# A two-block network's delta rule: the level products of the block inversion on 64 columns instead of 128

## Chip, core and metric

The kernel runs on one core of a Trainium2 chip. The metric is the device time of one execution in microseconds (us); the profile is of one further execution of the same program. A core has a matrix engine (TensorE, PE in the profile; its weight loads are listed as PEld), a vector engine (VectorE, DVE), a scalar engine (ScalarE, ACT), GpSimd (POOL) and SyncE (SP), which follow instruction streams of their own and wait for one another on semaphores.

## What is computed

The network has a first block (attention, a gated linear recurrence, two feed-forward parts) and a second block whose mixer has a gated delta rule and a retention. All data are float32. Only the delta rule is touched. Per direction (forward, backward) and head it computes, chunk by chunk:

```python
G = jnp.cumsum(gc, axis=-1)
decay = jnp.where(incl, jnp.exp(jnp.where(incl, diff, 0.0)), 0.0)
kb = kc * bc[..., None]
A = jnp.where(strict, jnp.einsum('nbhid,nbhjd->nbhij', kb, kc) * decay, 0.0)
rhs = jnp.concatenate([vc * bc[..., None], kb * jnp.exp(G)[..., None]], axis=-1)
sol = lax.linalg.triangular_solve(A + jnp.eye(CHUNK, dtype=A.dtype), rhs,
                                  left_side=True, lower=True, unit_diagonal=True)
u, w = sol[..., :dv], sol[..., dv:]
...
v_new = u_c - jnp.einsum('bhck,bhkv->bhcv', w_c, S)
o = jnp.einsum('bhck,bhkv->bhcv', q_c, S) + jnp.einsum('bhij,bhjv->bhiv', qk_c, v_new)
S = gl * S + jnp.einsum('bhck,bhcv->bhkv', k_c, v_new)
```

## The kernel before

The sequence of the second block has 512 tokens, four chunks of 128 (`TT2`); four heads (`H4`) and two directions (`DIRS`, the index d). Instead of solving the triangular system the kernel inverts I + A. The 16x16 blocks on the diagonal are inverted by DVE alone (`invert_blocks`), pass through DRAM and come back as `inverse_rows`; three levels (`LEVELS`, the index l) then join blocks of 16, 32 and 64 into blocks of 32, 64 and 128.

All engines' instructions are written out by hand, in loops over `step` (0 to 3, one chunk of each direction a step). A step goes as follows.

- DVE expands the block inverses into a block-diagonal 128x128 matrix X for each head (`expand`, L1482; for step 0 at the start of the loop, behind the retention's last `output_part`, L1428; for later steps at the end of the step before). PE transposes it (L1911), ACT copies the result to XT (L1109). In steps 2 and 3 PE also does 16 records of `decay_transposed` (L1858).
- Level l, for each d: PE multiplies `Am[d]` with XT into bank 4d (L1925, semaphore `Y`); DVE multiplies the bank with the level's mask into Yt (L1554, `Y_out`). The mask is nonzero only where the row lies in one block of a pair and the column in the other, so half of Yt's columns are always zero. Then PE computes X'Yt into bank 4d+1 (L1932) and, but for the last level, Yt'X into bank 4d+2 (L1934), and signals `Z`; DVE subtracts these from XT (L1572) and X (L1574) and signals `X_out`, for which PE waits ahead of the next level's first product of that direction.
- Between the masks and the subtractions DVE does other work of the step: in level 0 the right-hand sides Rv and Rk (L1560 to L1563), in some levels a part of the retention's norm or of the output gate (`beside`: L1512 to L1516, L1528 to L1530, L1536), in steps 2 and 3 the decay masks (L1569). In the last level of steps 2 and 3 PE does the products of q and k (L1929) ahead of X'Yt.
- Behind the last level PE computes wT (L1940), vnew (L1946 to L1952), from step 2 on the outputs, and the state update dS (L1965), with ACT's copies between (L1123, L1126).

Each product goes through `mm` (L204), so PE's records all stand under L205; `heads` issues four of them, one a head, into one bank of 512 columns. One f32 product leaves two records of PE and two of PEld. The arena is one large on-chip buffer in which the regions are laid out by hand.

Of the kernel before, what the change touches and what calls it, by code (L numbers as in the profile page):

```python
# [13 lines left out]
P = 128  # L14
# [104 lines left out]
def build_program(nc, A, out):  # L119
    ctx = ExitStack()  # L120
    with ctx:
# [5 lines left out]
        def S_(name):  # L127
            if name not in sems:
                sems[name] = ctx.enter_context(nc.semaphore(name))
            return sems[name]  # L130
# [515 lines left out]
        St, kdec, ET = free[12:14], free[14:16], free[16:18]  # L646
        left = [region(o + 512 * i, H4, P) for o, m in ((20224, 4), (18176, 4), (6144, 4), (5120, 2)) for i in range(m)]
        X, XT, Yt, Rk, Rv, wT, vnew = (left[2 * i:2 * i + 2] for i in range(7))
        tmpr = region(29728, H4, P)
        rsq = region(8704, 32)  # L650
        sqk = region(26656, 3072)
# [37 lines left out]
        def B4(b):  # L689
            return ps[:, b, :].rearrange("p (h d) -> p h d", h=H4)  # L690
# [462 lines left out]
        def _(dve):  # L1153
# [388 lines left out]

            for step in range(STEPS):
                if step == 0:
                    dve.wait_ge(S_("inverse_rows_in"), 16 * 2 * NB)
                    for d in DIRS:
                        expand(step, d)

                if step:
                    dve.wait_ge(S_("vnew"), 2 * step)  # L1550
                for l in range(LEVELS):
                    for d in DIRS:
                        dve.wait_ge(S_("Y"), level(step, l, d))
                        v.tensor_tensor(Yt[d], B4(4 * d), bh(lvl[:, d * LEVELS + l, :]), ALU.mult).then_inc(S_("Y_out"), 1)  # L1554
                    if l == 0:

                        for d in DIRS:
                            t = TILE_OF[d][step]
                            bt = beta[:, t, 4 * d:4 * d + 4]
                            v.tensor_tensor(small[:, 176 + 4 * d:180 + 4 * d], bt, EX[:, C_GE if d else C_LE, t, 4 * d:4 * d + 4], ALU.mult).then_inc(S_("beg"), 1)  # L1560
                            v.tensor_tensor(Rv[d], v_t[:, t, :, :], bc(bt), ALU.mult)
                            dve.wait_ge(S_("beg"), nth(step, d))
                            v.tensor_tensor(Rk[d], kn[:, t, :, :], bc(small[:, 176 + 4 * d:180 + 4 * d]), ALU.mult).then_inc(S_("R"), 1)  # L1563
                    if (step, l) in beside:
                        beside[step, l]()
                    if l == 1 and step >= 2:
                        for d in DIRS:
                            dve.wait_ge(S_("decay"), 2 * TT2 + 2 + later(step, d))
                            v.tensor_tensor(ET[d], ET[d], bh(cst[:, C_GE if d else C_LE, :]), ALU.mult).then_inc(S_("ET"), 1)  # L1569
                    for d in DIRS:  # L1570
                        dve.wait_ge(S_("Z"), level(step, l, d))
                        last = v.tensor_tensor(XT[d], XT[d], B4(4 * d + 1), ALU.subtract)  # L1572
                        if l < LEVELS - 1:
                            last = v.tensor_tensor(X[d], X[d], B4(4 * d + 2), ALU.subtract)  # L1574
                        last.then_inc(S_("X_out"), 1)
                if step < 3:
                    for d in DIRS:
                        expand(step + 1, d)
                if step >= 2:

                    for d in DIRS:
                        dve.wait_ge(S_("ET"), later(step, d))
                        dve.wait_ge(S_("qk"), later(step, d))
                        v.tensor_tensor(ET[d], B4(4 * d + 2), ET[d], ALU.mult).then_inc(S_("Pm"), 1)
                if step < 3:
                    for d in DIRS:
                        dve.wait_ge(S_("dS"), nth(step, d))
                        update_state(St[d], 0, step, d, 4 * d + 3, S_("state"))
                if step >= 2:
                    for d in DIRS:  # L1590
                        dve.wait_ge(S_("o"), later(step, d))
                        output_part(0, step, d, 4 * d, 4 * d + 2)
# [34 lines left out]
        def _(pe):  # L1627
# [216 lines left out]
            def heads(bank, left_of, right_of, start=True, stop=True):  # L1844
# [2 lines left out]
                    last = mm(ps[:, bank, h * P:(h + 1) * P], left_of[:, h, :], right_of[:, h, :], start, stop)  # L1847
                return last

            def tile(a, t):  # L1850
                return a[:, :, t * P:(t + 1) * P]

# [50 lines left out]
            for step in range(STEPS):  # L1903

                pe.wait_ge(S_("o_out"), 4 + max(step - 2, 0) * 2)
                if step:
                    pe.wait_ge(S_("vnew_out"), 2 * step)
                for d in DIRS:
                    pe.wait_ge(S_("X_in"), nth(step, d))
                    for h in range(H4):  # L1910
                        last = nc.tensor.transpose(ps[:, 4 * d, h * P:(h + 1) * P], X[d][:, h, :], ident)  # L1911
                    last.then_inc(S_("X_turned"), 1)
                if step >= 2:
                    for d in DIRS:
                        pe.wait_ge(S_("gS"), 2 * TT2 + 2 + later(step, d))
                        pe.wait_ge(S_("state"), nth(step - 1, d))
                        decay_transposed(d, 4 * d + 3)
                for l in range(LEVELS):
                    for d in DIRS:
                        t = TILE_OF[d][step]  # L1920
                        if l:
                            pe.wait_ge(S_("X_out"), level(step, l - 1, d))
                        else:
                            pe.wait_ge(S_("XT_in"), nth(step, d))
                        heads(4 * d, Am[4 * d + t], XT[d]).then_inc(S_("Y"), 1)  # L1925
                    if l == LEVELS - 1 and step >= 2:
                        for d in DIRS:
                            t = TILE_OF[d][step]
                            heads(4 * d + 2, tile(kT, t), tile(qT, t - TT)).then_inc(S_("qk"), 1)  # L1929
                    for d in DIRS:  # L1930
                        pe.wait_ge(S_("Y_out"), level(step, l, d))
                        last = heads(4 * d + 1, X[d], Yt[d])  # L1932
                        if l < LEVELS - 1:
                            last = heads(4 * d + 2, Yt[d], X[d])  # L1934
                        last.then_inc(S_("Z"), 1)
                if step:
                    for d in DIRS:
                        pe.wait_ge(S_("X_out"), level(step, LEVELS - 1, d))
                        pe.wait_ge(S_("R"), nth(step, d))
                        heads(4 * d, Rk[d], XT[d]).then_inc(S_("wT"), 1)  # L1940
                for d in DIRS:

                    if step == 0:
                        pe.wait_ge(S_("X_out"), level(step, LEVELS - 1, d))
                        pe.wait_ge(S_("R"), nth(step, d))
                        heads(4 * d + 1, XT[d], Rv[d]).then_inc(S_("vnew"), 1)  # L1946
                    else:
                        pe.wait_ge(S_("wT_out"), nth(step - 1, d))
                        pe.wait_ge(S_("state"), nth(step - 1, d))
                        for h in range(H4):  # L1950
                            mm(ps[:, 4 * d + 1, h * P:(h + 1) * P], XT[d][:, h, :], Rv[d][:, h, :], True, False)
                            last = mm(ps[:, 4 * d + 1, h * P:(h + 1) * P], wT[d][:, h, :], St[d][:, h, :], False, True)  # L1952
                        last.then_inc(S_("vnew"), 1)
                if step >= 2:
                    for d in DIRS:
                        heads(4 * d, tile(qT, TILE_OF[d][step] - TT), St[d])
                if step < 3:
                    for d in DIRS:
                        pe.wait_ge(S_("vnew_out"), nth(step, d))
                        pe.wait_ge(S_("kdec"), nth(step, d))  # L1960
                        if step >= 2:
                            pe.wait_ge(S_("decay"), 2 * TT2 + 2 + later(step, d))
                        elif step:
                            pe.wait_ge(S_("state"), nth(step - 1, d))
                        heads(4 * d + 3, kdec[d], vnew[d]).then_inc(S_("dS"), 1)  # L1965
                if step >= 2:
                    for d in DIRS:
                        pe.wait_ge(S_("Pm"), later(step, d))
                        pe.wait_ge(S_("vnew_out"), nth(step, d))
                        heads(4 * d + 2, ET[d], vnew[d]).then_inc(S_("o"), 1)  # L1970
# [152 lines left out]
```

## Time and profile before

| | us |
|---|---|
| median of three executions | 1566.75 |
| lowest, highest | 1566.56, 1570.99 |
| the profiled execution, its own time | 1564.96 |
| its span in the profile | 1563.2 |
| stretch from the first transposes of step 0 (L1911) to the last records of step 3 | 1193.1 to 1316 |

In the page, busy time is the time in which an engine had an instruction under way, as a share of the span. In the rows further down "x48" is a count of records; "[0.73 <-DVE arena L1574]" is the time that the engine stood idle just before, and the instruction that ended the wait. The windows' rows give, for a stretch in us from the start of the span, each engine's busy time, then the granted TensorE clock as a share of 2.4 GHz (0.50 is 1.2 GHz), then DMA.

### The profile page before, as it was taken

The numbers are of one execution on the slowest core, as the hardware profiler recorded it, in microseconds if no ns is written. First come the engines' busy times: TensorE is split into PE (matmuls) and PEld (weight loads), VectorE is DVE, ScalarE is ACT, GpSimd is POOL, SyncE is SP. The second block draws the span as 40 slices with busy tenths as digits, with TensorE's granted clock in tenths as the row PEclk, the third lists the DMA queues.
The fourth block names the chain that finished last, engine by engine and source line by source line (L and its number), as shares of the span: only waits on it lengthen the run. The fifth ranks groups of instructions, "written<-read, shape, count | busy, mean of one in ns | idle before, by whom it ended". The sixth has DMA issues, their size and how long they took to land.

```text
span 1563.2 us, 20913 instructions
## 1 busy us (share of the span) xinstructions
PE 1408.3 (90%) x8768; PEld 1199.9 (77%) x8768; DVE 840.9 (54%) x1315; ACT 600.1 (38%) x916; POOL 61.8 (4%) x91
## 2 busy tenths in 40 slices
PE   6999989789998989889998969999866988899997
PEld 4899978678997869779997845444856887499986
DVE  4454443356676556756665535420357755455565
ACT  4444443445554546645554431100120111234453
POOL 1000000010000010010000010000140100000000
PEclk9999999799999989999999979999697999899999
DMA  9644344056664544245664541222120000244542
GB/s 345 227 153 162 112 158 162 31 202 235 231 232 162 211 180 162 108 175 216 227 231 189 193 188 62 100 108 108 54 61 14 1 1 1 108 162 162 204 174 81
DMA packets 31099, 230.26 MB, mean 147 GB/s; under 512 B 11121, under 2 KB 14577, under 8 KB 17953
## 3 DMA queue, kind: packets, MB, share of 16 engines
q1 hardware_dynamic: 18464, 217.49, 37.6%
q10 hardware_dynamic: 11536, 7.80, 1.6%
q0 software_dynamic: 1008, 3.67, 0.6%
q8 instruction: 69, 1.13, 0.3%
q14 instruction: 22, 0.17, 0.0%
HBM read 225.50 MB, written 3.44 MB: 146 GB/s over the span
## 4 chain that ended last, share of the span: by engine, by line
PE 83%; DVE 9%; ACT 4%; issue 2%; DMA 1%; ACTq 1%; POOL 0%; POOLq 0%; DVEq 0%
PE ps L382 26%; PE ps L205 24%; PE ps L495 15%; PE ps L434 9%; PE ps L425 4%; PE ps L466 2%; DVE parts L339 2%; PE ps L1700 1%; ACT parts L328 1%; DMA par<-in_par 1%; DVE arena L1214 1%; PE ps L1664 1%; PE ps L1839 0%; DVE arena L1465 0%; DMA arena<-in_ctx 0%
## 5 line engine op out<-in xcount | busy, mean ns | idle before, releaser
L339 DVE TENSOR_TENSOR parts<-ring,parts 128x1024 fp32r<-128x1024 f32 x314 | 382.7, 1224 | 370.9 <-ACT parts L328 259.7
L328 ACT ACTIVATE parts<-ring 128x1024 fp32r<-128x1024 f32 x314 | 330.9, 1057 | 387.6 <-PE ps L382 195.3
L382 PEld LDWEIGHTS ps<-hparts,parts 128*128 128x128 f32 x3360 | 411.0, 195 | 19.3 <-issue 10.2
L382 PE MATMUL ps<-hparts,parts 128*128 128x256 f32 x3360 | 415.2, 286 | 10.7 <-DVE hparts L267 4.4
L495 PE MATMUL ps<-parts 128*128 128x512 f32 x1032 | 244.2, 399 | 24.7 <-DVE gates L1201 12.9
L495 PEld LDWEIGHTS ps<-parts 128*128 128x128 f32 x1032 | 198.3, 193 | 70.6 <-DVE gates L1201 14.5
L205 PE MATMUL ps<-arena 128*128 128x128 f32 (+3 forms) x1350 | 186.9, 298 | 39.4 <-DVE arena L1499 16.4
L205 PEld LDWEIGHTS ps<-arena 128*128 128x128 f32 (+1 forms) x1350 | 174.0, 202 | 52.3 <-DVE arena L1499 16.6
L434 PE MATMUL ps<-hparts,parts 128*128 128x256 f32 x1152 | 140.4, 284 | 0.7 <-ACT arena L888 0.7
L434 PEld LDWEIGHTS ps<-hparts,parts 128*128 128x128 f32 x1152 | 138.7, 192 | 1.1 <-ACT arena L888 1.1
L205 PE MATMUL ps<-ring,arena 128*128 128x512 f32 x288 | 126.0, 599 | 5.2 <-ACT arena L1135 5.2
L205 PEld LDWEIGHTS ps<-ring,arena 128*128 128x128 f32 x288 | 55.2, 192 | 74.7 <-issue 69.0
L1214 DVE SCALAR_TENSOR_TENSOR arena<-ps,par,arena 128x255 f32<-128x255 f32 (+1 forms) x192 | 79.3, 475 | 13.9 <-ACT arena L922 13.1
L425 PE MATMUL ps<-parts,hparts 128*128 128x512 f32 x288 | 67.0, 391 | 4.4 <-DVE hparts L267 2.4
L205 PE MATMUL ps<-arena,ring 128*128 128x512 f32 (+1 forms) x192 | 69.0, 521 | 1.2 <-ACT arena L287 1.2
L425 PEld LDWEIGHTS ps<-parts,hparts 128*128 128x128 f32 x288 | 53.6, 188 | 17.0 <-ACT arena L888 3.3
L205 PEld LDWEIGHTS ps<-arena,ring 128*128 128x128 f32 x192 | 36.4, 190 | 33.3 <-issue 30.1
L305 POOL TENSOR_SCALAR smallp<-small 128x1 f32<-128x1 f32 x24 | 8.2, 340 | 1119.6 <-ACT arena L545 858.0
L466 PE MATMUL ps<-hparts,parts 128*128 128x256 f32 x384 | 48.4, 289 | 2.0 <-DVE hparts L267 2.0
L466 PEld LDWEIGHTS ps<-hparts,parts 128*128 128x128 f32 x384 | 47.8, 197 | 2.5 <-DVE parts L339 2.4
L1344 DVE SCALAR_TENSOR_TENSOR arena<-ps,arena 128x508 f32<-128x508 f32 (+3 forms) x48 | 31.6, 659 | 27.9 <-ACT arena L1024 26.7
L922 ACT ACTIVATE arena<-ps,par 128x256 f32<-128x256 f32 x96 | 46.0, 559 | 0.0
(201 smaller groups left out, 899.5 us busy)
## 6 DMA issues: line engine op xcount, KB each, us to landing
ring<-in_W SPq DMA_DIRECT2D x101, 2048.0 KB, 7.8
arena<-distance_tables SPq DMA_DIRECT2D x8, 384.0 KB, 8.3
gains<-in_gains POOLq DMA_DIRECT2D x5, 512.0 KB, 5.3
arena<-in_gate_w ACTq DMA_DIRECT2D x1, 2048.0 KB, 10.0
matrices<-arena ACTq DMA_DIRECT2D x8, 256.0 KB, 2.7
x<-in_x SPq DMA_DIRECT2D x1, 1024.0 KB, 6.0
gates<-in_ada_gate_b POOLq DMA_DIRECT2D x2, 512.0 KB, 13.4
arena<-in_ctx ACTq DMA_DIRECT2D x1, 1024.0 KB, 7.0
```

Of the source, the lines that this page charges most:

```text
L205: return nc.tensor.matmul(o, l, r, start=start, stop=stop)
L328: last = nc.scalar.activation(unit_weights(n, 0, weights), weights, ACT.Copy)
L339: last = nc.vector.tensor_tensor(unit_weights(n, 1, weights), weights, unit_weights(n, 0, weights), ALU.subtract)
L382: last = nc.tensor.matmul(ps[:, 4 + 2 * (j % 2) + n // 2, (n % 2) * S:(n % 2 + 1) * S], parts[:, u % NPARTS, w_part, k * P:(k + 1) * P], h ...
L425: last = nc.tensor.matmul(ps[:, banks[t], :], hparts[:, x_part, k, t * P:(t + 1) * P], parts[:, u % NPARTS, w_part, w0:w0 + 512], start=k ...
L434: last = nc.tensor.matmul(ps[:, banks[n // 2], (n % 2) * S:(n % 2 + 1) * S], parts[:, u % NPARTS, w_part, k * P:(k + 1) * P], hparts[:, x_ ...
L466: last = nc.tensor.matmul(ps[:, 4 + 2 * (i % 2) + n // 2, (n % 2) * S:(n % 2 + 1) * S], parts[:, u % NPARTS, w_part, k * P:(k + 1) * P], h ...
L495: last = nc.tensor.matmul(ps[:, 2 * t + half, :], parts[:, n % NPARTS, x_part, D + t * P:D + (t + 1) * P], parts[:, n % NPARTS, w_part, w0 ...
L922: last = nc_a.activation(u[j % 2][:, n, :], src, ACT.Identity, scale=pcol("ffn_conv_w", (layer * 3 + 2) * 48 + ft), bias=pcol("ffn_conv_b" ...
L1214: last = v.scalar_tensor_tensor(dst, src, pcol("ffn_conv_w", (layer * 3 + tap) * 48 + ft), dst, ALU.mult, ALU.add)
L1344: last = v.scalar_tensor_tensor(o_, i_, hw2[:, tap * 12 + n:tap * 12 + n + 1], o_, ALU.mult, ALU.add)
L1664: last = nc.tensor.transpose(ps[:, 6 + n % 2, (i % 4) * P:(i % 4 + 1) * P], L[a % 2][:, gg, c:c + P], ident)
```

## The change

Only the columns in which a level's result can be nonzero are streamed, written, masked and subtracted: every second group of w = 16, 32 or 64 columns, 64 of 128. Two views do this: `half(a, l, second)` picks these groups of a 128-column matrix, and `half_bank(b, l)` is the first half of a PSUM bank (four heads of 64 columns) with the same grouping. A new helper `half_heads` issues four products with a 64-column moving operand; the stationary operand keeps its 128 columns. Since Yt stays a stationary operand of Yt'X in levels 0 and 1, it keeps its full width there, with a matrix of its own for each level (Yt for level 0, the new Yw for level 1), and its other columns have to be zero: they are set once, by four memsets at the start of step 0. Level 2 needs no such operand and packs its 64 columns in the new Yl. The new regions lie in a part of the arena that is free at that time. Nothing moves between engines, no wait is added but the one that DVE has for its own memsets, and the order of all other work is the same.

```diff
+        Yw = [region(31744 + 512 * d, H4, P) for d in range(2)]
+        Yl = [region(32768 + 256 * d, H4, P // 2) for d in range(2)]
+        def half(a, l, second):
+            w = BLK << l
+            v = a.rearrange("p h (b s w) -> p h b s w", s=2, w=w)
+            return v[:, :, :, int(second), :]
+        def packed(a, l):
+            return a.rearrange("p h (b w) -> p h b w", w=BLK << l)
+        def half_bank(b, l):
+            return packed(ps[:, b, 0:H4 * P // 2].rearrange("p (h d) -> p h d", h=H4), l)
+        def y_columns(d, l):
+            return packed(Yl[d], l) if l == LEVELS - 1 else half((Yt, Yw)[l][d], l, d == 0)
...
                 if step == 0:
+                    for d in DIRS:
+                        v.memset(Yw[d], 0.0)
+                        last = v.memset(Yt[d], 0.0)
+                    link(last)
                     dve.wait_ge(S_("inverse_rows_in"), 16 * 2 * NB)
...
-                        v.tensor_tensor(Yt[d], B4(4 * d), bh(lvl[:, d * LEVELS + l, :]), ALU.mult).then_inc(S_("Y_out"), 1)
+                        mask = half(lvl[:, d * LEVELS + l:d * LEVELS + l + 1, :], l, d == 0)
+                        mask = mask.to_broadcast([P, H4] + list(mask.shape[2:]))
+                        v.tensor_tensor(y_columns(d, l), half_bank(4 * d, l), mask, ALU.mult).then_inc(S_("Y_out"), 1)
...
-                        last = v.tensor_tensor(XT[d], XT[d], B4(4 * d + 1), ALU.subtract)
+                        xt, xx = half(XT[d], l, d == 0), half(X[d], l, d == 1)
+                        last = v.tensor_tensor(xt, xt, half_bank(4 * d + 1, l), ALU.subtract)
                         if l < LEVELS - 1:
-                            last = v.tensor_tensor(X[d], X[d], B4(4 * d + 2), ALU.subtract)
+                            last = v.tensor_tensor(xx, xx, half_bank(4 * d + 2, l), ALU.subtract)
...
+            def half_heads(bank, left_of, right_of, l):
+                o = half_bank(bank, l)
+                for h in range(H4):
+                    last = mm(o[:, h, :, :], left_of[:, h, :], right_of[:, h, :, :], True, True)
+                return last
...
-                        heads(4 * d, Am[4 * d + t], XT[d]).then_inc(S_("Y"), 1)
+                        half_heads(4 * d, Am[4 * d + t], half(XT[d], l, d == 0), l).then_inc(S_("Y"), 1)
...
-                        last = heads(4 * d + 1, X[d], Yt[d])
+                        last = half_heads(4 * d + 1, X[d], y_columns(d, l), l)
                         if l < LEVELS - 1:
-                            last = heads(4 * d + 2, Yt[d], X[d])
+                            last = half_heads(4 * d + 2, (Yt, Yw)[l][d], half(X[d], l, d == 1), l)
```

## Rows read from the trace of the kernel before

**Rows 1.** The page, part 1: busy us, share of the span, instructions of each engine.

```profile
PE 1408.3 (90%) x8768; PEld 1199.9 (77%) x8768; DVE 840.9 (54%) x1315; ACT 600.1 (38%) x916; POOL 61.8 (4%) x91
```

**Rows 2.** The chain of waits, 1190 to 1320 us: shares by line.

```profile
by line: PE ps L205 59.6%; DVE arena L1428 4.8%; DVE arena L1572 4.4%; PE ps L1911 4.0%; DVE arena L1563 3.8%; DVE arena L1574 3.7%; DVE arena L1561 3.3%; issue 2.4%; DVE arena L1554 2.2%; DVE arena L1440 1.7%; DVE arena L1426 1.6%; DVE are
```

**Rows 3.** Windows of steps 0, 1 and 2 (its levels 0 and 1).

```profile
1193.00:1221.10 28.10, 23.96 (x169) 23.22 (x170) 18.11 (x32) 4.84 (x20) 2.37 (x2) 0.84 0.00 1
1222.30:1241.10 18.80, 16.00 (x128) 14.81 (x128) 16.08 (x28) 0.51 (x2) 2.11 (x3) 1.00 0.00 1
1251.10:1265.70 14.60, 12.62 (x107) 11.90 (x106) 12.18 (x22) 0.60 (x1) 1.44 (x2) 1.00 0.01 1
```

**Rows 4.** Timeline of PE in step 1: start us, length us, engine, line, records, wait before.

```profile
1222.37 5.85 PE L205 MATMUL ps<-arena 128*128 128x128 f32 x48 [0.25 <-ACT arena L1109]
1228.95 5.93 PE L205 MATMUL ps<-arena 128*128 128x128 f32 x48 [0.73 <-DVE arena L1574]
1235.33 4.29 PE L205 MATMUL ps<-arena 128*128 128x128 f32 x32 [0.46 <-DVE arena L1574]
1241.12 7.53 PE L205 MATMUL ps<-arena 128*128 128x128 f32 x64 [1.49 <-DVE arena L1572]
```

**Rows 5.** Groups by line and shape, DVE: busy us, mean ns of one, idle before.

```profile
L1554 DVE TENSOR_TENSOR arena<-ps,arena 128x512 f32<-128x512 f32 x24 | 16.6, 691 | 20.2 <-PE ps L205 19.6
L1572 DVE TENSOR_TENSOR arena<-arena,ps 128x512 f32<-128x512 f32 x24 | 16.3, 683 | 6.9 <-PE ps L205 6.6
...
L1367 DVE TENSOR_TENSOR arena<-ps,arena 128x256 f32<-128x256 f32 x6 | 2.5, 414 | 0.0
...
L1485 DVE MEMSET arena<- 128x512 f32 x1 | 0.5, 485 | 0.2 <-DVE arena L1455 0.2
```

**Rows 6.** Timeline of step 0.

```profile
1192.26 1.28 DVE L1482 TENSOR_TENSOR arena<-arena 128x512 f32<-128x512 f32 x2
...
1193.09 1.94 PE L1911 MATMUL ps<-cst,arena 128*128 128x128 f32 x8 [3.69 <-DVE arena L1482]
1194.86 7.46 PE L205 MATMUL ps<-arena 128*128 128x128 f32 x48
...
1214.36 6.88 PE L205 MATMUL ps<-arena 128*128 128x128 f32 x56 [0.48 <-DVE arena L1574]
```

**Rows 7.** Timeline of step 2, levels 0 and 1.

```profile
1251.14 5.75 PE L205 MATMUL ps<-arena 128*128 128x128 f32 x48
...
1256.29 0.68 DVE L1536 SCALAR_TENSOR_TENSOR arena<-arena 128x512 f32<-128x512 f32 x1
...
1258.35 6.82 PE L205 MATMUL ps<-arena 128*128 128x128 f32 x56 [1.46 <-DVE arena L1574]
...
1265.65 15.73 PE L205 MATMUL ps<-arena 128*128 128x128 f32 x136 [0.49 <-DVE arena L1574]
```

**Rows 8.** Windows of long product runs (columns as named in the text), and of one pause.

```profile
1266.00:1281.00 15.00, 15.00 (x135) 14.85 (x133) 7.53 (x18) 2.39 (x4) 0.00 (x0) 1.00 0.00 1
1098.10:1103.10 5.00, 5.00 (x48) 5.00 (x46) 0.69 (x1) 0.60 (x1) 0.00 (x0) 1.00 0.76 256
...
1103.30:1106.90 3.60, 3.60 (x18) 3.56 (x17) 0.00 (x0) 0.00 (x0) 0.00 (x0) 0.50 0.46 196
1111.80:1121.80 10.00, 10.00 (x48) 10.00 (x48) 2.09 (x12) 0.00 (x0) 0.00 (x0) 0.50 0.00 0
...
1130.60:1137.40 6.80, 6.80 (x63) 6.59 (x61) 2.80 (x5) 4.74 (x10) 2.04 (x2) 1.00 0.00 0
1195.40:1198.70 3.30, 3.30 (x18) 3.30 (x17) 0.71 (x2) 0.26 (x1) 0.00 (x0) 0.50 0.00 0
1198.90:1202.20 3.30, 3.30 (x31) 3.23 (x29) 3.30 (x8) 0.00 (x0) 0.00 (x0) 1.00 0.00 0
1189.50:1193.00 3.50, 0.00 (x0) 0.00 (x0) 3.36 (x11) 0.00 (x0) 0.00 (x0) 0.85 0.03 4
```

**Rows 9.** Timeline of PE: the products of 64 columns in the kernel before.

```profile
1121.97 2.37 PE L205 MATMUL ps<-arena,cst 128*128 128x64 f32 x10
```

## The prediction

> **What bounds the kernel now.** I read the page first: TensorE (PE) is busy 90% of the span and VectorE (DVE) 54% [rows 1]. That is a mean over many stages; the change touches one of them, the chunk loop of the delta rule between 1193 and 1316 us, so from there on I read only that stage. The chain of waits cut to it gives the matrix products 59.6% of the time, and most of the rest goes to DVE lines, the level lines L1554, L1572 and L1574 among them [rows 2]. So this stage is an exchange between two engines. The busy times agree: in step 1 PE is busy for 16.0 and DVE for 16.1 of 18.8 us, in step 2's first levels 12.6 and 12.2 of 14.6, at a granted clock of 1.00; in step 0 the clock averages 0.84 [rows 3]. (An f32 product leaves two records, so eight records are four heads.) The timeline then shows who waits for whom: in step 1 PE starts level 0 at 1222.37, level 1 at 1228.95, the last level at 1235.33 and the next part at 1241.12, each after a wait for L1574 or L1572 of 0.5 to 1.5 us [rows 4].
>
> **Terms: DVE.** The three level lines fall from 128x512 to 128x256. Today one takes 0.68 to 0.69 us; the nearest row, two operands of 128x256 with one in PSUM (L1367), takes 0.414 us [rows 5]. The stepped access costs nothing extra by the expansion L1482, which reads runs of 16 and still takes 1.28 us for two of 512 columns, as much as two plain ones do [rows 6]. So each saves 0.27 us.
> Level 0 of each step is a DVE chain: mask of the second direction, the right-hand sides, two subtractions, then PE may start. Mask and two subtractions save 0.28 + 0.54 = 0.82 us. In step 1 the level takes 1228.95 - 1222.37 = 6.58 us and would take 5.8; PE's own 48 records are 5.4 (below), so it remains late by 0.4. Four steps: 3.3 us.
> Level 1 of step 1 (6.38 us) loses the same and a wait of about 0.2 between the two directions, and is then PE's 5.4: 1.0 us. Its last level has one subtraction: 0.28 + 0.27 + 0.2 = 0.75.
> In step 2, level 1 and the first direction of level 2 run from 1258.35 to 1265.65, 7.30 us for 56 records, which need 6.3 back to back [rows 7]; with a rest of 0.1 us the gain is 0.95. Step 3 repeats these rows: 1.9 for both. In step 0 the wait of 0.48 us before 1214.36 goes [rows 6]. In the last level of steps 0, 2 and 3 PE runs without a gap, so a faster DVE brings nothing there.
> Sum: 3.3 + 1.0 + 0.75 + 1.9 + 0.5 = 7.4 us, if PE goes at the same pace as now.
>
> **Terms: the memsets.** Four of 128x512 go in ahead of the first expansion. At that place DVE has no idle time: PE waits 3.69 us for L1482, which starts as soon as the retention's L1428 ends [rows 6]. The one memset of this size takes 0.485 us [rows 5]; two L1482 of 0.68 take 1.28, an overlap of 0.08, so 4 x 0.40 and a semaphore wait of 0.1: 1.7 us added, nothing hiding it. Bounds: 0.8 (if later ones run at half the time) and 2.1 (no overlap).
>
> **Terms: TensorE.** 256 products, 512 records, stream 64 columns where they streamed 128. The obvious gain would be half their time, but the rows speak against any. At clock 1.00, 134 records of 128 columns take 15.00 us, 0.112 each; 46 records of 16 columns, whose weights are as large, take 5.00 us, 0.109 to 0.111. At clock 0.50, 47 records of one column take 10.00 us, 0.213 each, and ten of 64 columns 2.37, the last 0.42 long, so 0.217; 17 of 128 columns take 3.30, about 0.2 [rows 8]. At either level the spacing doesn't depend on the columns, so the 128x128 weight load sets it. Term: 0, at most 0.003 x 512 = 1.5 us.
> A rule of the Trainium skill says otherwise. "TensorE: Matmul & The Clock Gate", section Back-to-back issue gap, gives a spacing that grows with the streamed columns and is about twice as long for 128 as for 64; by it alone PE would gain up to half, 0.056 a record. The rows above differ from it, and the measurement decides.
>
> **Terms: the clock.** This is the part that decides. While PE ran 16-column products, with no gap and its weight loads busy all the time, the clock fell from 2.4 to 1.2 GHz (1.00 up to 1103.1, 0.50 from 1103.3) and stayed there through the one-column and the ten 64-column products; behind them come 128-column transposes, and from 1130.6 it is 1.00 [rows 8, 9]. Whether it holds, or returns, in a long run of 64-column products no row shows: they lie between a case that lost the clock and one that holds it. Two places matter.
> Step 0 starts at 1.2 GHz now, behind a pause (0.85 in it), and is back at 2.4 by 1198.9, behind 3.3 us of 128-column products at 0.50 [rows 8]. The ten 64-column products didn't bring it back, so I take it that the step's inversion stays low: 128 records x 0.213 = 27.3 us. Today they take from 1194.86 to 1217.05 (24 records after 1214.36), 22.2 us [rows 6]: 5.1 more, and DVE's gains of this step (0.8 and 0.5) are gone, since PE is the late one. The 32 128-column records behind bring the clock back; 12 of them at 0.213 cost 1.2 us more (0 to 3.2, none or all). Step 0: 1.7 + 5.1 + 1.2 = +8.0. Its bounds: +0.4 where the clock returns as today and DVE's gains stay (1.7 - 1.3), and +10.
> Step 1: -0.8 - 1.0 - 0.75 = -2.6, with pauses of 0.4 us at most before its last level.
> Step 2 has a longer one: the gates L1536 lie in its level 0, PE waits 1.46 us today [rows 7], some 1.0 still after the gain of 0.8 (7.2 - 0.8 - 5.4), amid 64-column products on both sides. Today the clock holds over 1.46 us between 128-column products (1.00) [rows 3] and falls in a pause of 3.5 (0.85) [rows 8]. Between these ends I take it that it falls: a pause between products of 64 columns is nearer to the 16-column case than today's is. Of the 64 records from there to the next 128-column products (L1929) some 53 then cost 0.101 more, 5.4 (the fall comes a little behind the pause; all 64 would be 6.5, half of them 3.2), and another 12 of those products 1.2; with the gain of 1.75: +4.8. If the clock holds: -1.75.
> Step 3 has no gates and a pause of 0.4: -1.75.
> Sum: 8.0 - 2.6 + 4.8 - 1.75 = +8.5 us. The profiled execution took 1564.96 us (span 1563.2), 1.8 below the median of 1566.75; against its own time that is 1573.4, against the median 1575.2.
>
> **The rivals.**
> 1. The clock is low only in step 0: 8.0 - 2.6 - 1.75 - 1.75 = +1.9, 1568.7 us. For it: steps 1 and 2 stand at 1.00 today over several pauses. Against: those pauses lie in 128-column work.
> 2. The other side: 64 columns are enough for the clock, step 0 recovers as now, and DVE's shorter operations decide: 1.7 - 7.4 = -5.7 us, 1561.0. It decides from 1198 us on, if step 0's level 0 still lifts the clock. For it: the only 64-column row is ten records long. Against: the 16-column stream.
> 3. The streamed columns set the pace after all: a record of 64 takes 0.056 us, half of 0.112. Then PE also gains where it runs without a gap: 0.056 x 48 in level 1 and x 32 in the last of steps 0, 2 and 3, at most 4.5 x 3 = 13.4 on top of the 5.7, so 1548 to 1561; DVE's chain takes part of it. The rows of 16 columns are against it. (This is how the Trainium skill's page "TensorE: Matmul & The Clock Gate", in the section named above, would have it.)
> 4. 64 columns never hold the clock: steps 1 and 3 run low too. Step 1 would take 27.3 instead of 18.8, and step 3 loses 0.101 on about 112 records, 11.3: 8.0 + 8.5 + 4.8 + 11.3 = +33 us at the worst, 1600; +15 to +20 if only one of them falls. Against: nothing but the distance from 16 columns to 64.
>
> **How the numbers follow.** Forecast 0.45, 1575.2 us, own range 1571 to 1579. Rival 1: 0.27, 1565 to 1572. Rival 2: 0.16. Rival 3: 0.02. Rival 4: 0.10. About 0.3%, 4.7 us, is what a measurement of this kernel can tell from no change. Faster by more: most of rivals 2 and 3, 0.15. Within: most of rival 1 with the near ends of 2 and of the forecast, 0.30. Slower: 0.55. The range leaves out rivals 2 and 3 and the far half of 4: 1565 to 1584, which takes in the memsets' bounds and the 3 us that the clock's return can shift.
>
> **What would show it.** Right: in the profile after, records of 64 columns 0.112 or 0.213 us apart, never 0.06; L1554, L1572 and L1574 at about 0.41 us; PE's wait before the first transposes 1.7 us longer; the clock of step 0 near 0.5 up to the products behind the inversion, and a second low stretch in step 2. Wrong: a clock of 1.00 in step 0's levels 1 and 2 (rival 2), 1.00 throughout step 2 (rival 1), or spacings that follow the columns (rival 3). The weakest step is step 2, where no row has 64 columns and a pause.

## The result, and the profile after

The changed kernel takes 1579.84 us in the median of five executions (1576.66 to 1580.34); the one before took 1566.75, also of five (1566.56 to 1570.99). The ratio is 1.0072, with a 95% interval from 1.0056 to 1.0088: slower by 0.7%. (It is that of the means, which differ by 11.3 us; the medians differ by 13.1.) The forecast was 1575.2 us within 1565 to 1584; its own range, without the rivals, was 1571 to 1579. The profiled execution took 1579.86 us, its span is 1578.0.

The page's first part, after; it answers to [rows 1]:

```profile
PE 1427.4 (90%) x8768; PEld 1219.6 (77%) x8768; DVE 826.4 (52%) x1319; ACT 600.1 (38%) x916; POOL 61.9 (4%) x91
```

PE issues as many records as before and is busy 19.1 us longer, though 512 of the records stream half the columns; DVE is busy 14.5 us less. So DVE got its shorter operations, and PE became slower; 6.4 of its 19.1 us lie ahead of the changed stage (shown below, under the run again).

Groups by line and shape in the chunk loop after (busy us, mean ns of one, idle before). L1579, L1598 and L1600 are the lines that were L1554, L1572 and L1574 [rows 5]; L1565 and L1566 are the memsets:

```profile
L205 PE MATMUL ps<-arena 128*128 128x64 f32 x512 | 76.9, 325 | 1.4 <-DVE arena L1600 1.2 <-ACT arena L1128 0.2
L1579 DVE TENSOR_TENSOR arena<-ps,arena 128x256 f32<-128x256 f32 x24 | 10.2, 425 | 24.9 <-PE ps L205 24.6
L1598 DVE TENSOR_TENSOR arena<-arena,ps 128x256 f32<-128x256 f32 x24 | 10.0, 418 | 21.2 <-PE ps L205 21.2
L1600 DVE TENSOR_TENSOR arena<-arena,ps 128x256 f32<-128x256 f32 x16 | 6.6, 413 | 0.0
...
L1565 DVE MEMSET arena<- 128x512 f32 x2 | 1.0, 485 | 0.1
L1566 DVE MEMSET arena<- 128x512 f32 x2 | 1.0, 485 | 0.1
```

(PE's mean of 325 ns is a record's length to its modelled end, and neighbours overlap; how far apart they start is read from the windows below.) The first line of subtractions waited 6.6 us for PE before and now waits 21.2: the exchange has turned round, DVE waits and PE is late.

Where PE is late is seen in its timeline after (start, length, records, wait before), which answers to [rows 4, 6, 7]:

```profile
1201.64 1.94 PE L1944 MATMUL ps<-cst,arena 128*128 128x128 f32 x8 [5.98 <-DVE arena L1501]
1203.41 33.53 PE L205 MATMUL ps<-arena 128*128 128x64 f32 x160
1236.79 1.04 PE L1944 MATMUL ps<-cst,arena 128*128 128x128 f32 x8
1238.07 5.57 PE L205 MATMUL ps<-arena 128*128 128x64 f32 x48 [0.25 <-ACT arena L1128]
1243.80 9.31 PE L205 MATMUL ps<-arena 128*128 128x64 f32 x80 [0.15 <-DVE arena L1600]
1254.22 7.53 PE L205 MATMUL ps<-arena 128*128 128x128 f32 x64 [1.11 <-DVE arena L1598]
1261.58 1.04 PE L1944 MATMUL ps<-cst,arena 128*128 128x128 f32 x8
...
1270.59 28.27 PE L205 MATMUL ps<-arena 128*128 128x64 f32 x192 [0.88 <-DVE arena L1600]
1301.95 1.09 PE L1944 MATMUL ps<-cst,arena 128*128 128x128 f32 x8 [3.09 <-DVE arena L1447]
...
1310.29 20.14 PE L205 MATMUL ps<-arena 128*128 128x64 f32 x176 [0.15 <-DVE arena L1600]
1330.27 0.93 PE L2008 MATMUL ps<-cst,arena 128*128 128x128 f32 x7
```

(A row merges neighbours of one line, and is printed with the first one's shape: the 160 records from 1203.41 are 128 of 64 columns and 32 of 128.) Step 0 has no wait left in it and is longer by 7 us. Windows of the four steps after, then of three stretches in them (PE, PEld, DVE, ACT, POOL busy, granted clock, DMA), the first three of which answer to [rows 3], where those of steps 1 and 2 hold the inversion alone:

```profile
1201.60:1236.80 35.20, 35.16 (x169) 34.95 (x170) 13.98 (x32) 4.84 (x20) 2.31 (x2) 0.51 0.00 0
1236.80:1261.60 24.80, 23.29 (x203) 22.69 (x202) 15.14 (x34) 3.47 (x6) 4.10 (x5) 1.00 0.00 1
1261.60:1301.90 40.30, 36.38 (x266) 36.05 (x264) 20.65 (x54) 4.67 (x8) 3.36 (x4) 0.83 0.00 1
1301.90:1330.30 28.40, 28.19 (x249) 27.97 (x250) 11.88 (x28) 4.67 (x8) 0.00 (x0) 1.00 0.01 1
1204.00:1230.00 26.00, 26.00 (x124) 26.00 (x123) 11.17 (x27) 2.66 (x17) 1.65 (x1) 0.50 0.00 1
...
1238.50:1243.00 4.50, 4.50 (x43) 4.50 (x42) 3.31 (x8) 0.01 (x1) 1.68 (x2) 1.00 0.01 4
1273.40:1286.90 13.50, 13.50 (x65) 13.50 (x65) 3.80 (x9) 0.00 (x0) 0.00 (x0) 0.50 0.00 0
```

Three things stand in them. A run of 64-column products is no faster than one of 128: at clock 1.00 PEld has 42 weight loads in 4.50 us, 0.107 to 0.112 with those cut by the ends; at 0.50 some 122 in 26.0, 0.213. The whole inversion of step 0 runs at 1.2 GHz; over the step the mean is 0.51, where it was 0.84 before. And step 2, which was at 1.00, has a stretch of 13.5 us at 1.2 GHz behind the pause of 0.88 us at 1270.59.

What follows is counted in two pieces. "The loop" is from the start of the retention's last product record to the first transposes behind step 3 (L1975 before, L2008 after): 127.0 us before, 134.9 after, 7.9 more. The profiled execution is longer by 14.9 (1579.86 - 1564.96), so some 7 us lie elsewhere, 6.3 of them ahead of the loop, where both kernels have the same instructions. The experiments ask after both.

### The profile page after: what moved, and what is told of

It reads as the page before. It is cut to its first block, busy times and chain, and to the rows that moved or that the text cites. A ratio compares the mean times of both kernels' runs of the same rounds, so it can differ in the third digit from the quotient of the medians.

```text
span 1578.0 us, 20918 instructions
## 1 busy us (share of the span) xinstructions
PE 1427.4 (90%) x8768; PEld 1219.6 (77%) x8768; DVE 826.4 (52%) x1319; ACT 600.1 (38%) x916; POOL 61.9 (4%) x91
## 4 chain that ended last, share of the span: by engine, by line
PE 83%; DVE 8%; ACT 4%; issue 2%; DMA 1%; ACTq 1%; POOL 0%; POOLq 0%; DVEq 0%
PE ps L382 25%; PE ps L205 25%; PE ps L495 15%; PE ps L434 9%; PE ps L425 4%; PE ps L466 2%; DVE parts L339 2%; PE ps L1726 1%; ACT parts L328 1%; DMA par<-in_par 1%; DVE arena L1233 1%; PE ps L1690 1%; PE ps L1865 0%; DVE arena L1484 0%; DMA arena<-in_ctx 0%
## 5 line engine op out<-in xcount | busy, mean ns | idle before, releaser
L495 PEld LDWEIGHTS ps<-parts 128*128 128x128 f32 x1032 | 199.7, 194 | 71.1 <-DVE gates L1220 14.5
L205 PE MATMUL ps<-arena 128*128 128x128 f32 (+4 forms) x1350 | 202.7, 318 | 31.8 <-DVE arena L1518 16.4
L205 PEld LDWEIGHTS ps<-arena 128*128 128x128 f32 (+1 forms) x1350 | 192.4, 222 | 42.2 <-DVE arena L1518 16.6
L1233 DVE SCALAR_TENSOR_TENSOR arena<-ps,par,arena 128x255 f32<-128x255 f32 (+1 forms) x192 | 79.3, 475 | 13.9 <-ACT arena L941 13.1
L205 PEld LDWEIGHTS ps<-arena,ring 128*128 128x128 f32 x192 | 36.4, 190 | 33.3 <-issue 30.1
L1363 DVE SCALAR_TENSOR_TENSOR arena<-ps,arena 128x508 f32<-128x508 f32 (+3 forms) x48 | 31.6, 659 | 28.0 <-ACT arena L1043 26.7
## 6 DMA issues: line engine op xcount, KB each, us to landing
gates<-in_ada_gate_b POOLq DMA_DIRECT2D x2, 512.0 KB, 13.5
```

Source lines behind the costliest of these rows:

```text
L205: return nc.tensor.matmul(o, l, r, start=start, stop=stop)
L495: last = nc.tensor.matmul(ps[:, 2 * t + half, :], parts[:, n % NPARTS, x_part, D + t * P:D + (t + 1) * P], parts[:, n % NPARTS, w_part, w0 ...
L1233: last = v.scalar_tensor_tensor(dst, src, pcol("ffn_conv_w", (layer * 3 + tap) * 48 + ft), dst, ALU.mult, ALU.add)
L1363: last = v.scalar_tensor_tensor(o_, i_, hw2[:, tap * 12 + n:tap * 12 + n + 1], o_, ALU.mult, ALU.add)
```

## The experiments

In all of them, "before" was timed beside them on the same chip. The median is that of all executions of a run; the lengths are from its one profile. The lengths of steps are from one start of the transposes of X to the next, "wait" is from the retention's last record to the first of these starts. All in us:

| kernel | median, ratio to before (95%) | wait | step 0 | step 1 | step 2 | step 3 | loop |
|---|---|---|---|---|---|---|---|
| before | - | 4.0 | 28.0 | 27.4 | 36.0 | 31.7 | 127.0 |
| changed | 1579.84, 1.0072 (1.0056 to 1.0088) | 6.3 | 35.1 | 24.8 | 40.4 | 28.3 | 134.9 |
| again | 1577.55, 1.0051 (1.0031 to 1.0070) | 6.3 | 35.1 | 24.8 | 40.4 | 28.3 | 134.8 |
| wide | 1565.72, 0.9974 (0.9960 to 0.9988) | 6.3 | 26.7 | 25.0 | 34.1 | 29.8 | 121.9 |
| wide_pool | 1561.08, 0.9948 (0.9928 to 0.9968) | 4.0 | 26.5 | 25.0 | 34.1 | 28.4 | 118.0 |
| gates_later | 1569.30, 1.0006 (0.9991 to 1.0022) | 6.3 | 34.8 | 24.8 | 33.3 | 28.3 | 127.5 |
| step0_wide | 1570.57, 1.0015 (1.0004 to 1.0027) | 6.3 | 26.7 | 26.4 | 40.4 | 28.3 | 128.0 |
| wide_pool_gates | 1563.68, 0.9958 (0.9941 to 0.9974) | 4.0 | 26.5 | 25.0 | 33.4 | 29.7 | 118.6 |
| narrow_kept | 1560.57, 0.9948 (0.9934 to 0.9961) | 4.0 | 25.9 | 24.8 | 33.3 | 29.7 | 117.6 |

The first four runs (again to gates_later) had a median of 1569.42 for the kernel before beside them, the last three 1567.94.

**again: the changed kernel once more.** No edit.

> The changed kernel once more, for two things. (a) The step terms: memsets 2.2 us, step 0 low in clock from its transposes to the products behind the inversion, step 1 at 1.00, step 2 low from behind its pause. If they are the kernel's own, the chunk loop is 7 to 9 us longer than before, as in its first profile (7.9); if they were chance, at least one of the low stretches is missing. (b) What lies ahead of the chunk loop: in its first profile 6.3 us were lost there, where nothing was changed. If that belongs to the program, the median is again some 13 us above the kernel before and the loop starts some 6 us later; if it was that execution's chance, the median is 6 to 9 us above it.

The loop is 134.8 us, with the same low stretches in steps 0 and 2: the step terms belong to the kernel. The median is 8.1 us above that of before (1577.55 - 1569.42), as (b) expected of chance. What lies ahead of the loop is the same code as before, and its length differs from one profiled execution to the next. Windows from 20 us to the retention's last record, first of the kernel before, then of the changed one, then of again:

```profile
20.00:1189.00 1169.00, 1064.23 (x6447) 893.70 (x6446) 622.74 (x994) 478.87 (x723) 43.17 (x59) 0.94 0.44 161
```

```profile
20.00:1195.30 1175.30, 1070.63 (x6449) 898.61 (x6448) 622.88 (x994) 478.96 (x723) 43.24 (x59) 0.94 0.44 160
```

```profile
20.00:1193.50 1173.50, 1068.50 (x6449) 896.91 (x6449) 622.98 (x994) 478.76 (x724) 43.12 (x59) 0.94 0.44 160
```

DVE and ACT are busy for the same time to 0.3 us; PE's time differs by 6.4 us for the same records, some 6450. A shorter piece shows why, the same 413 records of PE in the trace of before and in the one after:

```profile
275.00:366.00 91.00, 72.26 (x413) 62.31 (x414) 48.10 (x86) 40.02 (x68) 4.79 (x9) 0.86 0.38 142
```

```profile
278.20:371.80 93.60, 74.95 (x413) 64.44 (x414) 48.08 (x86) 40.05 (x68) 4.80 (x9) 0.81 0.37 139
```

DVE's and ACT's times are equal, PE's is 2.7 us longer, and the granted clock was 0.81 instead of 0.86. The part ahead of the loop ends at 1189.1 us in the one profile of before and anywhere from 1191.6 to 1196.6 in the other eight, in no order of their edits. That one profile is of a short execution (1564.96 us, where the medians of before are 1566.75 to 1569.42). So of the 13.1 us between the first two medians the loop explains 7.9. That the other 5 are this spread is likely but not shown, as only one execution of each run has a trace; the second comparison, 8.1, is nearer to the loop's 7.9.

**wide: 128 columns on PE, 256 on DVE.**

```diff
-  half_heads(4 * d, Am[4 * d + t], half(XT[d], l, d == 0), l).then_inc(S_("Y"), 1)
+  heads(4 * d, Am[4 * d + t], XT[d]).then_inc(S_("Y"), 1)
...
-  last = half_heads(4 * d + 1, X[d], y_columns(d, l), l)
+  last = heads(4 * d + 1, X[d], (Yt, Yw)[l][d]) if l < LEVELS - 1 else twice_heads(4 * d + 1, X[d], Yl[d])
...
-  last = half_heads(4 * d + 2, (Yt, Yw)[l][d], half(X[d], l, d == 1), l)
+  last = heads(4 * d + 2, (Yt, Yw)[l][d], X[d])
...
-  v.tensor_tensor(y_columns(d, l), half_bank(4 * d, l), mask, ALU.mult).then_inc(S_("Y_out"), 1)
+  v.tensor_tensor(y_columns(d, l), half(B4(4 * d), l, d == 0), mask, ALU.mult).then_inc(S_("Y_out"), 1)
...
-  last = v.tensor_tensor(xt, xt, half_bank(4 * d + 1, l), ALU.subtract)
+  last = v.tensor_tensor(xt, xt, half(B4(4 * d + 1), l, d == 0), ALU.subtract)
...
-  last = v.tensor_tensor(xx, xx, half_bank(4 * d + 2, l), ALU.subtract)
+  last = v.tensor_tensor(xx, xx, half(B4(4 * d + 2), l, d == 1), ALU.subtract)
```

DVE so reads its 64 columns out of the full bank; `twice_heads`, a new helper, streams the 64 packed columns of the last level's X'Yt twice.

> The level products stream 128 columns again, as in the kernel before; DVE's three lines stay at 128x256, and the memsets stay. If 64 columns are what loses the clock: step 0 returns to 1.00 in its level 0 and step 2 stays at 1.00; DVE's 7.4 us come in, less 2.2 for the memsets, so the chunk loop is about 5 us shorter than before and 13 shorter than in the changed kernel. If something else lost it (the pause in itself, the memsets, DVE's stepped access): the clock is low in the same stretches, and the loop stays 5 us or more longer than before.

The loop is 121.9 us, 5.1 below before and 13.0 below the changed kernel; the ratio is 0.9974. Windows of the steps in wide:

```profile
1197.90:1224.60 26.70, 23.82 (x168) 23.25 (x169) 13.81 (x32) 4.83 (x20) 2.27 (x2) 0.81 0.00 1
1224.60:1249.60 25.00, 23.47 (x203) 22.71 (x202) 15.18 (x35) 3.47 (x6) 4.12 (x5) 1.00 0.00 1
1249.60:1283.70 34.10, 30.16 (x266) 29.63 (x264) 20.68 (x54) 4.67 (x8) 3.36 (x4) 0.99 0.00 1
```

Step 0 is back at a mean of 0.81 and step 2 at 0.99, over the same pause, in PE's timeline of wide:

```profile
1258.66 21.98 PE L205 MATMUL ps<-arena 128*128 128x128 f32 x192 [0.88 <-DVE arena L1600]
```

The 192 records that took 28.27 us behind 0.88 us of waiting take 21.98 behind the same wait. What differs is the moving columns of PE, and with them the place in the bank from which DVE reads, at the same speed (0.415 to 0.425 us a line here, 0.413 to 0.425 in the changed kernel). So it is the 64 columns that cost the clock, not the pause in itself, the memsets or DVE's stepped reads. Nor are PE's stepped reads of the moving operand needed for the clock to stay low: in the last level the 64 columns lie together, and step 0 of the changed kernel stays at 0.50 through that level too. The granted clock of whole executions says the same of those without a trace: 0.929 to 0.936 in all 13 of the changed kernel, 0.939 to 0.946 in the 12 of wide, 0.940 to 0.948 in the 43 of before beside the runs.

**wide_pool: wide, with the memsets on GpSimd.**

```diff
+  for d in DIRS:
+      nc.gpsimd.memset(Yw[d], 0.0)
+      last = nc.gpsimd.memset(Yt[d], 0.0)
+  last.then_inc(S_("Y_zeroed"), 1)
...
-  for d in DIRS:
-      v.memset(Yw[d], 0.0)
-      last = v.memset(Yt[d], 0.0)
-  link(last)
+  dve.wait_ge(S_("Y_zeroed"), 1)
```

The first part stands in GpSimd's stream, behind its last rkdec, the second in DVE's at the start of step 0.

> As wide, and the four memsets go to GpSimd, which does them during the block inversion, long before they are needed; DVE waits for one semaphore that is long set. If the memsets are on the path in full: 2.2 us less than wide, the chunk loop about 7 us shorter than before, and PE's wait ahead of the first transposes is 3.7 us as before instead of 6.0. If DVE would wait there anyway for the block inverses to land: within 0.3 us of wide.

PE's wait ahead of the first transposes, in the timeline of wide_pool, is that of before again:

```profile
1200.44 1.94 PE L1952 MATMUL ps<-cst,arena 128*128 128x128 f32 x8 [3.69 <-DVE arena L1505]
```

That is 2.3 us less than in wide. The loop is 3.9 us shorter than in wide, and 9.0 shorter than before where some 7 were expected; 1.3 of that stand in step 3, which in wide has a low stretch of the clock at its start (mean 0.95) and here none (1.00). That is not the edit's: wide_pool_gates, with the same memsets, has the low stretch again (29.7 us, 0.95). The ratio to before is 0.9948, so the kernel with short DVE operations and full products is 0.5% faster than the one it came from.

**gates_later: one output gate in another level.**

```diff
-  (2, 0): lambda: delta_gates(0), (2, 2): lambda: delta_gates(1)}
+  (2, 1): lambda: delta_gates(0), (2, 2): lambda: delta_gates(1)}
```

> The changed kernel with one half of the output gates (L1555) moved from level 0 to level 1 of step 2, so that the pause of PE between these levels shrinks from 0.9 to some 0.2 us; in level 1 there is room beside the products. If the clock falls in step 2 for the pause amid 64-column products: step 2 stays at 1.00 and the loop is 5.5 to 7 us shorter than in the changed kernel, with step 0 as low as there. If 64 columns alone lose it, given time: the clock falls in step 2 all the same, and the loop changes by less than 1.5 us.

The windows of steps 0 and 2 in gates_later, and PE's start of level 1 in step 2:

```profile
1198.40:1233.20 34.80, 34.78 (x168) 34.57 (x169) 13.96 (x32) 4.84 (x20) 2.29 (x2) 0.52 0.00 0
...
1258.00:1291.30 33.30, 30.06 (x266) 29.65 (x264) 20.62 (x54) 4.67 (x8) 3.38 (x4) 1.00 0.00 1
```

```profile
1266.29 5.91 PE L205 MATMUL ps<-arena 128*128 128x64 f32 x51 [0.16 <-DVE arena L1600]
```

With a pause of 0.16 instead of 0.88 us step 2 stays at 1.00 and takes 33.3 instead of 40.4, 7.1 less; step 0 stays low. The loop is 7.4 us shorter, a little more than the 5.5 to 7 expected. One gate of 0.7 us on DVE, moved by one level, is worth ten times its own length, and brings the changed kernel level with the one before (1.0006). Ten of the 12 executions had a mean clock of 0.938 to 0.941; the two others, at 0.933 and 0.935, were the longest, and where they lost it no trace shows.

**step0_wide: 128 columns in step 0 alone.** The edit to the changed kernel is that of wide, in step 0 only.

> The changed kernel with 128-column products in step 0 alone; steps 1 to 3 keep 64. If 64 columns only fail to bring a lost clock back (and otherwise hold it except over a pause): step 0 is as short as in wide, 26.5 to 27 us instead of 35, steps 1 to 3 are as in the changed kernel, low again in step 2, and the loop is 126 to 127 us. If 64 columns wear the clock down wherever they run: step 1 loses it soon after step 0 gave it back, and the loop stays above 131 us.

Step 0 is 26.7 us, as in wide, so 8.4 of the changed kernel's time are its step 0. Step 1 came out 1.5 us longer than expected, 26.4, and the loop at 128.0: above the range of the first reading, well below the second. Windows of step 1 and of 3.6 us in it:

```profile
1226.40:1252.80 26.40, 24.88 (x202) 24.28 (x201) 15.17 (x35) 3.47 (x6) 4.12 (x5) 0.94 0.00 1
...
1243.90:1247.50 3.60, 3.60 (x18) 3.60 (x19) 1.44 (x3) 0.60 (x1) 0.00 (x0) 0.53 0.00 0
```

The clock held through 128 records of 64 columns, then fell at the pause of 1.1 us ahead of the 128-column products behind the inversion, and these brought it back. In the changed kernel the same pause (1254.22 above) left it at 1.00, as in the three other profiles with 64 columns in step 1 (24.8 us each). So at this place it falls in some executions and not in others.

**wide_pool_gates and narrow_kept: width alone.** The first is wide_pool with the moved gate. The second is the same, but with 64 columns in steps 1 to 3 (step0_wide with both other edits).

> wide_pool with the first output gate moved from level 0 to level 1 of step 2, as in gates_later. PE's pause of 0.88 us between these levels shrinks to some 0.2: the loop is 117.3 us instead of 118.0. If the gate only moves the wait into level 1: 118.0 as before. Either way the clock of step 2 is 1.00, as it is in wide_pool.

> As wide_pool_gates, but steps 1 to 3 stream 64 columns: the two differ in the width of 384 records alone, with no pause over 0.4 us before the last level of step 1. If the weight load sets the spacing: records 0.112 us apart at 1.00 in both, and the loops within 0.5 us of each other. If columns cost time: the narrow loop is shorter by up to 0.056 us on each record that PE runs without a gap, 5 us or more. If the clock is lost at the pause of 1.1 us before the products behind step 1's inversion: the narrow loop is longer by 1.5 to 3 us.

The moved gate takes 0.7 us out of step 2 (34.1 to 33.4), as expected; the loop is nevertheless 118.6, 0.6 longer than that of wide_pool and 1.3 longer than expected, since step 3 begins with a low stretch in this profile. In narrow_kept the clock is lost nowhere between the 64-column products. Windows of steps 1 and 2, wide_pool_gates first, then narrow_kept:

```profile
1227.10:1252.10 25.00, 23.48 (x202) 22.71 (x202) 15.17 (x35) 3.47 (x6) 4.12 (x5) 1.00 0.01 1
1252.10:1285.50 33.40, 30.16 (x266) 29.64 (x264) 20.62 (x54) 4.67 (x8) 3.37 (x4) 0.99 0.00 1
```

```profile
1222.20:1247.00 24.80, 23.28 (x202) 22.68 (x201) 15.14 (x35) 3.47 (x6) 4.09 (x5) 1.00 0.01 1
1247.00:1280.30 33.30, 30.08 (x266) 29.66 (x264) 20.63 (x54) 4.67 (x8) 3.40 (x4) 0.99 0.00 1
```

At the same clock a step with half the columns is 0.1 to 0.2 us shorter: that is all that PE gets from the change, against the weight load that both carry. The loops differ by 1.0 us, more than the 0.5 expected; 0.6 of it is step 0, where both stream 128 columns and the clock came back earlier in one profile (0.87 against 0.83). The medians, 1560.57 and 1563.68, have overlapping intervals; whether narrow_kept is the faster of the two is open. Both, and wide_pool, are faster than the kernel before by 0.4 to 0.5%.

## Why the prediction held, and where its terms were off

The forecast's mechanism is what happened: DVE's gain came in, PE gained nothing, step 0 stayed at 1.2 GHz for its whole inversion and step 2 lost the clock behind its pause. That the sum came so near is partly luck, as terms missed in both directions. By its terms:

- **DVE, 0.27 us an operation, 7.4 in all.** The lines take 0.413 to 0.425 us instead of the 0.414 forecast. Where PE kept the clock the gain is there: step 1 is 2.6 us shorter (27.4 to 24.8; -2.6). Wide, which has all of it, gains 7.4 in the loop against before if its wait's 2.3 are added back (127.0 - 121.9 + 2.3): 1.3, 2.4, 1.9 and 1.9 in the four steps, where the forecast had 1.3, 2.55, 1.75 and 1.75. (One reading of [rows 4] was loose: ahead of level 0 of step 1 PE waits 0.25 us for ACT's copy, not for DVE. No term rests on it.)
- **Memsets, 1.7 us.** They cost 2.3, beyond the bound of 2.1. This term was mis-sized: it took an overlap of 0.08 us between neighbours from the expansion rows. In the timeline of DVE after there is none, a memset of 0.48 starts every 0.54:

```profile
1198.66 0.48 DVE L1565 MEMSET arena<- 128x512 f32 x1
1199.20 0.48 DVE L1566 MEMSET arena<- 128x512 f32 x1
1199.74 0.48 DVE L1565 MEMSET arena<- 128x512 f32 x1
1200.29 0.48 DVE L1566 MEMSET arena<- 128x512 f32 x1
```

- **PE, 0.** Right, with the spacing of 0.112 and 0.213 us as the few-column rows had it [rows 8, 9]. Rival 3 is out. The prediction took its rule from the Trainium skill's "TensorE: Matmul & The Clock Gate", section Back-to-back issue gap; the table there, in which the spacing falls with the columns, is of a product by itself. The same section says of a stream of weight loads and products that both set the spacing. The trace agrees as far as the weight load goes: PEld is busy all the time, in the 26.0 us at 0.50 as in the 4.50 at 1.00.
- **Step 0, +8.0.** It is +9.4: the wait 2.3 and the step 7.1. The inversion's 128 records at 0.213 are as forecast; mis-sized was the return of the clock, put at 12 of the 32 products behind. In the trace after 24 of PE's records from 1230.8 to 1235.7 are still at 0.50, as the window shows:

```profile
1230.80:1235.70 4.90, 4.90 (x24) 4.90 (x24) 1.62 (x3) 1.19 (x2) 0.00 (x0) 0.50 0.00 0
```

- **Step 2, +4.8.** It is +4.4 (36.0 to 40.4). That the clock falls there was the weakest step, chosen between two ends, and nothing in the trace of before decided it; wide and gates_later show both conditions that it took, the columns and the pause. Its size has luck in it. Forecast were 53 of the 64 records ahead of L1929's products at 1.2 GHz, and 12 behind, 65 in all. In the trace after the fall comes later, behind some 24 records, so that 40 of the 64 are low, and the return later too, after 24 more, 64 in all (a record cut by a window's end counts in that window):
```profile
1271.00:1273.20 2.20, 2.20 (x22) 2.20 (x21) 1.19 (x4) 0.00 (x0) 0.00 (x0) 1.00 0.03 7
1273.40:1281.80 8.40, 8.40 (x41) 8.40 (x41) 2.78 (x7) 0.00 (x0) 0.00 (x0) 0.50 0.00 0
1281.90:1286.90 5.00, 5.00 (x25) 5.00 (x25) 1.02 (x2) 0.00 (x0) 0.00 (x0) 0.50 0.00 0
```

- **Step 3, -1.75.** It is -3.3. About 1.6 of this is a low stretch at the start of step 3 in the trace of before (a window of the step has 0.95), which the trace after doesn't have and which wide and wide_pool show with and without. The forecast had taken the step of before as if it stood at 1.00 throughout; which profile has that stretch doesn't follow the edits (wide, wide_pool_gates and narrow_kept have it, the others not).
- **Sum, +8.5.** The loop's is +7.9. The memsets and the late return in step 0 took 1.4 us more than forecast; the low stretch of before in step 3 and step 2's 0.4 hid that. The first comparison gives +13.1, which is inside the whole range and 0.8 us beyond the forecast's own; the second gives +8.1. What the loop doesn't explain lies ahead of it, in code that the edit doesn't touch and whose end wanders by some 7 us over the nine profiles. The forecast saw only one profile and the spread of three executions, and gave this no room of its own.

Rival 1 (low in step 0 only) fell with the 13.5 us at 0.50 in step 2; it is what gates_later makes of the kernel, at +0.5 in the loop where the rival had 1.9, as the moved gate also takes 0.7 us of waiting out of it. Rival 2 (64 columns are enough, and the clock returns as now) fell with step 0; its time is that of wide, where full products bring the clock back: 5.1 in the loop where the rival had 5.7. Rival 4 fell: in step 1 of the changed kernel 128 records of 64 columns ran at 1.00 throughout.

## What to carry to other kernels

Before narrowing a product, look for what sets the spacing of its records: where the weight load does, as here, fewer moving columns buy next to nothing, and the gain is to be had on the engine that reads the result, which took half of a full bank as fast as a packed one. Then ask what the narrower product does to the clock: in this kernel a stage that began at 1.2 GHz stayed there for as long as its narrow products lasted, and a pause between them cost the clock. An operation of 0.7 us moved out of that pause was worth ten times its own length.

## What the runs showed of the hardware that was not expected

- 64-column f32 products, back to back, held 2.4 GHz once it was granted (steps 1 and 2 of narrow_kept, 1.00 and 0.99) and didn't bring it back when it was lost (26.0 us at 0.50 in step 0 after). So for the same products the clock here depended on what it was when they began.
- A pause of 0.88 us between such products cost 2.4 GHz in all three profiles that have it (changed, again, step0_wide), where one of 0.88 between 128-column products (wide, wide_pool) and one of 0.16 between 64-column ones (gates_later, narrow_kept) didn't; one of 1.1 us between 64-column products and 128-column ones did in one profile of five.
- DVE memsets of 128x512 follow one another at 0.54 us, 0.06 more than one lasts, though the tensor operations in the same stage start 0.08 us before the one ahead has ended.
